# Running sums of the state-space stage: spread by transfers through memory in place of TensorE products

**Trace summary.** How to read it: one execution, slowest core, us unless ns; L and a number is a source line. 1 busy time by engine, 2 the same in 40 slices (tenths; PEclk the granted TensorE clock), 3 DMA queues, 4 the chain that set the end, 5 groups by cost and what they waited for, 6 DMA issues and landing times. The chain is left out here.

```text
span 1663.5 us, 28489 instructions
## 1 busy us (share of the span) xinstructions
PE 1648.9 (99%) x10928; PEld 1487.8 (89%) x10928; DVE 1319.7 (79%) x2204; ACT 1084.4 (65%) x1828; POOL 761.7 (46%) x456
## 2 busy tenths in 40 slices
PE   9999999999999999999999999999999999999997
PEld 8998889998888899999788988899999878898887
DVE  7978887495987878885896699778887689579795
ACT  7677665676765584776663776657577665388572
POOL 8631105872110367764674521057675466351113
PEclk9999999999999999999999999999999999999999
DMA  8445646542555555453355456455445335545552
GB/s 309 162 159 187 222 156 201 190 122 96 182 191 187 198 174 187 164 176 127 127 170 196 154 180 213 166 188 198 153 171 177 127 128 178 177 154 202 189 184 83
DMA packets 81239, 287.10 MB, mean 173 GB/s; under 512 B 9168, under 2 KB 9680, under 8 KB 80976
## 3 DMA queue, kind: packets, MB, share of 16 engines
q1 hardware_dynamic: 79776, 282.10, 49.7%
q10 hardware_dynamic: 1328, 3.18, 0.5%
HBM read 283.90 MB, written 1.05 MB: 171 GB/s over the span
## 5 line engine op out<-in xcount | busy, mean ns | idle before, releaser
L565 POOL TENSOR_TENSOR w_lo<-w_raw,w_hi 128x1024 fp32r<-128x1024 f32 (+2 forms) x239 | 566.7, 2390 | 347.8 <-ACT w_hi L1520 268.3
L1520 ACT ACTIVATE w_hi<-w_raw 128x1024 fp32r<-128x1024 f32 (+1 forms) x544 | 542.8, 1033 | 243.5 <-PE lin L800 152.0
L565 DVE TENSOR_TENSOR w_lo<-w_raw,w_hi 128x1024 fp32r<-128x1024 f32 (+1 forms) x305 | 436.7, 1436 | 35.1 <-ACT w_hi L1520 34.1
L798 PE MATMUL lin<-hid_pair,w_hi 128*128 128x256 f32 x1152 | 330.0, 286 | 0.0
L799 PE MATMUL lin<-hid_pair,w_hi 128*128 128x256 f32 x1152 | 325.9, 283 | 0.0
L800 PE MATMUL lin<-hid_pair,w_lo 128*128 128x256 f32 x1152 | 325.9, 283 | 0.0
L798 PEld LDWEIGHTS lin<-hid_pair,w_hi 128*128 128x128 f32 x1152 | 220.9, 192 | 2.2 <-issue 1.4
L799 PEld LDWEIGHTS lin<-hid_pair,w_hi 128*128 128x128 f32 x1152 | 221.0, 192 | 0.3
L800 PEld LDWEIGHTS lin<-hid_pair,w_lo 128*128 128x128 f32 x1152 | 220.9, 192 | 0.0
L574 POOL TENSOR_TENSOR hid_pair<-arena,hid_pair 128x256 fp32r<-128x256 f32 x64 | 56.5, 888 | 289.1 <-ACT std L1595 171.1
L819 PE MATMUL logit<-h_pair,w_hi 128*128 128x512 f32 x540 | 146.7, 392 | 0.0
(11 more groups left out here) (415 smaller groups left out, 3505.2 us busy)
## 6 DMA issues: line engine op xcount, KB each, us to landing
w_raw<-in_upA SPq DMA_DIRECT2D x112, 512.0 KB, 4.3
w_raw<-in_upB SPq DMA_DIRECT2D x64, 512.0 KB, 4.6
w_raw<-in_xbc SPq DMA_DIRECT2D x48, 512.0 KB, 4.1
w_raw<-in_dnA SPq DMA_DIRECT2D x32, 512.0 KB, 4.2
w_raw<-in_dnB SPq DMA_DIRECT2D x32, 512.0 KB, 3.8
w_raw<-in_z SPq DMA_DIRECT2D x32, 512.0 KB, 4.5
w_raw<-in_gates SPq DMA_DIRECT2D x32, 512.0 KB, 4.2
w_raw<-in_ps SPq DMA_DIRECT2D x32, 512.0 KB, 3.8
```

Source lines behind the costliest of these rows:

```text
L565: eng.tensor_tensor(w_lo[slab.slot][:, half, part], w_raw[slab.slot][:, half, part], w_hi[slab.slot][:, half, part].bitcast(F32), ALU.subt ...
L798: nc.tensor.matmul(out, lhs[0], rhs[0], start=first, stop=False)
L1520: nc.scalar.activation(w_hi[slab.slot][:, half, part], w_raw[slab.slot][:, half, part], ACT.Copy)\
```

**Old kernel.**

| what | before |
| --- | --- |
| time, median of 3 runs | 1665.13 us (1665.08 to 1666.09) |
| the profiled execution's own time | 1665.27 us, span 1663.5 us |
| TensorE busy | 1648.9 us, 99% of the span |
| VectorE busy | 1319.7 us, 79% |
| ScalarE busy | 1084.4 us, 65% |
| GpSimd busy | 761.7 us, 46% |
| 792 to 802 us (gates stage): TensorE, VectorE, ScalarE busy | 10.00, 8.98, 6.45 us |
| 812 to 822 us (gates stage): TensorE, VectorE, ScalarE busy | 10.00, 7.31, 7.95 us |
| granted TensorE clock, mean | 0.999 of full speed |

**Reference program.**

```python
def ssd_scan(xdt, adt, bm, cm):
    ...
    A_cs = jnp.cumsum(A, axis=-1)
    tril = jnp.tril(jnp.ones((SSD_CHUNK, SSD_CHUNK), dtype=bool))
    seg = A_cs[..., :, None] - A_cs[..., None, :]
    Lmat = jnp.exp(jnp.where(tril, seg, -jnp.inf))
    CB = jnp.einsum('bclgn,bcsgn->bcgls', Cc, Bc)
    y_diag = jnp.einsum('bcgls,bgecls,bcsgep->bclgep', CB, Lmat, X)
    ...
def mamba2_branch(z, xbc, dt_raw, conv_w, conv_b, dt_bias, a_log, d_skip, norm_w):
    xbc = jax.nn.silu(causal_dwconv_2(xbc, conv_w, conv_b))
    ...
    dt = jax.nn.softplus(dt_raw.astype(jnp.float32) + dt_bias.astype(jnp.float32))
    A = -jnp.exp(a_log.astype(jnp.float32))
    y = ssd_scan(xs * dt[..., None], dt * A, bm, cm) + xs * d_skip[:, None]
    y = y.reshape(bsz, seq, SSD_INNER) * jax.nn.silu(z.astype(jnp.float32))
    ...
def hybrid_mixer(h, w_in, ...):
    a = dsa_attention(q, k, v, qi, ki, wi)
    b = mamba2_branch(z, xbc, dt_raw, ...)
    merged = jax.nn.sigmoid(g_attn) * (a @ w_proj_attn) + jax.nn.sigmoid(g_ssd) * (b @ w_proj_ssd)
    return merged @ w_out
```

**Patch.** The running sums of all 32 heads are stored to a scratch array in memory once per layer. For every chunk one transfer, issued by ScalarE, reads its two rows (2 KB) and writes them to all 128 partitions of `sums`, which lies over `std` and holds two chunks. The broadcast products on TensorE, the three-part split of the sums and the one-hot matrix are gone. VectorE takes the minima from `sums` in four operations per chunk, by head and half, with the results in `logit`; ScalarE takes the exponential of a head in three operations, of which the middle one reads `sums`. The transfers of the next pair of chunks are issued behind the exponentials of the pair before. GpSimd's split of a gates slab waits for the minima where it waited for the broadcast products.

```diff
@@ -326,12 +326,10 @@
         s.xt_tr = sem("xt_tr")
         s.xt_copied = sem("xt_copied")
         s.a_exp = sem("a_exp")
-        s.cum_hi = sem("cum_hi")
-        s.cum_lo = sem("cum_lo")
-        s.cum_chain = sem("cum_chain")
+        s.cum_stored = sem("cum_stored")
         s.ssd_cb = sem("ssd_cb")
         s.ssd_cbm = sem("ssd_cbm")
-        s.ssd_abc = sem("ssd_abc")
+        s.cum_spread = [sem(f"cum_spread{i}") for i in range(2)]
         s.ssd_seg = sem("ssd_seg")
         s.ssd_exp = sem("ssd_exp")
         s.ssd_m = sem("ssd_m")
@@ -412,10 +410,8 @@
         eps = sb("eps", [P, 1])
         acc = sb("acc", [P, 2, 2, T])
         sil = std[:, :, T:2 * T]
+        sums = std[:, :, :].rearrange("p b (h t) -> p (b h) t", t=T)
         score = arena[:, 57 * T:66 * T].rearrange("p (b n) -> p b n", b=3)
-        cum_parts = sb("cum_parts", [P, T], BF16)
-        cum_mid = sb("cum_mid", [SH, T], BF16)
-        ident_b = sb("ident_b", [P, SH], BF16)
         dt_tok_sb = sb("dt_tok_sb", [P, 4 * SH])
         dt_tok = dt_tok_sb[:, :].rearrange("p (i t h) -> p i t h", i=2, t=2)
         neg_cum_sb = sb("neg_cum_sb", [P, 2 * SH])
@@ -717,8 +713,6 @@
 
             nc.gpsimd.memset(zeros, 0.0)
             nc.gpsimd.memset(eps[:, :], EPS)
-            nc.gpsimd.memset(cum_parts[:, :], 0.0)
-            nc.gpsimd.memset(ident_b[:, :], 0.0)
             nc.gpsimd.memset(u_pad[:, :, 0:CF_TAPS - 1], 0.0)
             nc.gpsimd.memset(cf_two[:, :, T + 29:T + 30], 0.0)
             nc.gpsimd.memset(t_pad[:, :, 0:SC_TAPS - 1], 0.0).then_inc(s.pads, 1)
@@ -774,7 +768,7 @@
 
                 def gates_weights(slab, n, j):
                     if n + 1 < XCH // 2:
-                        pool.wait_ge(s.ssd_abc, XCH * l + 2 * n + 4)
+                        pool.wait_ge(s.ssd_seg, XCH * l + 2 * n + 4)
                     split_lo(pool, slab.ahead(SPLIT_AHEAD), 0)
                     ssd_gate(2 * n, 0)
                     if 2 * n + 1 < XCH - 1:
@@ -1367,15 +1361,6 @@
                         mm = nc.tensor.transpose(stat[:, i * P:i * P + P], xbc[:, 4 * quarter + i, t * P:t * P + P], ident)
                     mm.then_inc(s.xt_tr, 1)
 
-                def running_sums(c):
-
-                    if c >= 2:
-                        pe.wait_ge(s.ssd_exp, SH * l + 2 * c - 2)
-                    for i in range(2):
-                        head = ident_b[:, 2 * c + i:2 * c + i + 1].to_broadcast([P, P])
-                        mm = nc.tensor.matmul(logit[:, 2 * (c % 2) + i, :], head, cum_parts[:, :], start=True, stop=True)
-                    mm.then_inc(s.ssd_abc, 1)
-
                 for u in range(4):
                     t, kv = u // 2, u % 2
                     if u < 3:
@@ -1400,11 +1385,6 @@
                                               start=(st == 0), stop=(st == t))
                     mm.then_inc(s.da_pv, 1)
                     by_token(2 * u)
-                    if u == 3:
-                        pe.wait_ge(s.a_exp, l + 1)
-                        pe.wait_ge(s.cum_lo, l + 1)
-                        running_sums(0)
-                        running_sums(1)
                     if u in (1, 2):
                         slab_products(slab_at("z", 2 * u + 1, l), operand, between=lambda: by_token(2 * u + 1))
                     else:
@@ -1439,11 +1419,7 @@
 
                 group_cb(0)
                 for m in range(XCH // 2):
-                    def next_sums():
-                        for c in (2 * m + 2, 2 * m + 3):
-                            if c < XCH:
-                                running_sums(c)
-                    wide_pair("gates", m, l, operand, next_sums)
+                    wide_pair("gates", m, l, operand)
                     if m == 0:
                         pe.wait_ge(s.xt_copied, 8 * l + 8)
                     head_outputs(2 * m)
@@ -1857,11 +1833,6 @@
             ffn(1, 4, lambda c: pcol2(0, "mix_g", c))
 
 
-            act.wait_ge(s.loaded_later, 64)
-            for i in range(3):
-                rows = slice(i * SH, (i + 1) * SH)
-                nc.scalar.activation(ident_b[rows, :], ident[rows, rows], ACT.Copy)
-
             def layer(l):
                 opening("qi", 2 + l, None, l)
                 nc.scalar.activation(small[0:SH, 40:41], pcol2(l, "a_log")[0:SH, :], ACT.Exp).then_inc(s.a_exp, 1)
@@ -1908,12 +1879,20 @@
                     slab_at("xbc", n, l).wait_released(act)
                     nc.scalar.activation(xbc[:, 2 * n:2 * n + 2, :], acc[:, n % 2, :, :], ACT.Silu).then_inc(s.xbc_silu, 1)
 
+                def spread_sums(c):
+
+                    rows = dram["sums"][l, 2 * c:2 * c + 2, :].unsqueeze(0).to_broadcast([P, 2, T])
+                    act.dma_start(sums[:, 2 * (c % 2):2 * (c % 2) + 2, :], rows).then_inc(s.cum_spread[c % 2], 16)
+
                 def xbc_conv(slab, n, j):
                     slab.wait_done(act)
                     if n == 1:
                         act.wait_ge(s.dt_chain, DT_LINKS * (l + 1))
-                        nc.scalar.activation(cum_parts[0:SH, :], dtb[0:SH, 2, :], ACT.Copy).then_inc(s.cum_hi, 1)
+                        act.dma_start(dram["sums"][l, :, :], dtb[0:SH, 2, :]).then_inc(s.cum_stored, 16)
                     if n == 3:
+                        act.wait_ge(s.cum_stored, 16 * (l + 1))
+                        spread_sums(0)
+                        spread_sums(1)
                         act.wait_ge(s.dt_tr, l + 1)
                         nc.scalar.activation(neg_cum_sb[:, :], tr[:, 2 * SH:4 * SH], ACT.Copy, scale=-1.0)
                         nc.scalar.activation(dt_tok_sb[:, :], tr[:, 0:4 * SH], ACT.Copy).then_inc(s.dt_tok, 1)
@@ -1938,9 +1917,10 @@
 
                     act.wait_ge(s.ssd_seg, XCH * l + c + 1)
                     for head in (2 * c, 2 * c + 1):
-                        nc.scalar.activation(decay[:, head % 4, 0:T], logit[:, head % 4, :], ACT.Exp, bias=neg_cum[:, 0, head:head + 1])
-                        nc.scalar.activation(decay[:, head % 4, T:T + P], decay[:, head % 4, T:T + P], ACT.Exp,
-                                             bias=neg_cum[:, 1, head:head + 1]).then_inc(s.ssd_exp, 1)
+                        for t, to, of in ((0, slice(0, P), logit[:, head % 4, 0:P]), (0, slice(P, T), sums[:, head % 4, P:T]),
+                                          (1, slice(T, T + P), logit[:, head % 4, P:T])):
+                            ins = nc.scalar.activation(decay[:, head % 4, to], of, ACT.Exp, bias=neg_cum[:, t, head:head + 1])
+                        ins.then_inc(s.ssd_exp, 1)
 
                 def z_silu(slab, n):
                     nc.scalar.activation(zs[:, 2 * n:2 * n + 2, :], lin[slab.bank][:, :, :], ACT.Silu)\
@@ -1963,6 +1943,9 @@
                     if u == 3:
                         ssd_decay(0)
                         ssd_decay(1)
+                        act.wait_ge(s.ssd_exp, SH * l + 4)
+                        spread_sums(2)
+                        spread_sums(3)
                     slab = slab_at("z", 2 * u + 1, l)
                     slab.wait_done(act)
                     z_silu(slab, 2 * u + 1)
@@ -1994,6 +1977,10 @@
                     if m < XCH // 2 - 1:
                         ssd_decay(2 * m + 2)
                         ssd_decay(2 * m + 3)
+                    if m < XCH // 2 - 2:
+                        act.wait_ge(s.ssd_exp, SH * l + 4 * m + 8)
+                        spread_sums(2 * m + 4)
+                        spread_sums(2 * m + 5)
                     done(slab_at("gates", m, l))
                     if m in (3, 5):
                         g = (m - 3) // 2
@@ -2583,8 +2570,6 @@
                         ins = ts(sc4[:, i, :], sc4[:, i, :], small[:, 32 + i:33 + i], None, ALU.mult)
                     ins.then_inc(s.da_p, 1)
 
-                cp = Chain(dve, s.cum_chain, 2 * l)
-
                 def xbc_taps(slab, n, j):
                     b = j % 2
                     dve.wait_ge(s.xbc_t0, 12 * l + n + 1)
@@ -2620,13 +2605,14 @@
 
                 def ssd_seg(c):
 
-                    dve.wait_ge(s.ssd_abc, XCH * l + c + 1)
+                    dve.wait_ge(s.cum_spread[c % 2], 16 * (XCH // 2 * l + c // 2 + 1))
                     if c >= 2:
+                        dve.wait_ge(s.ssd_exp, SH * l + 2 * c - 2)
                         dve.wait_ge(s.ssd_m, SH * l + 2 * c - 2)
-                    at = 2 * (c % 2)
-                    for t, out in ((1, decay[:, at:at + 2, T:T + P]), (0, logit[:, at:at + 2, 0:P])):
-                        cum_here = dt_tok[:, 1, t, 2 * c:2 * c + 2].unsqueeze(2).to_broadcast([P, 2, P])
-                        ins = tt(out, logit[:, at:at + 2, t * P:t * P + P], cum_here, ALU.min)
+                    for head in (2 * c, 2 * c + 1):
+                        for t in range(2):
+                            part = slice(t * P, t * P + P)
+                            ins = ts(logit[:, head % 4, part], sums[:, head % 4, part], dt_tok[:, 1, t, head:head + 1], None, ALU.min)
```

(7 more changed lines are left out.)

**Estimate beforehand.** The prediction took TensorE, busy for 99% of the span, as the bound: 7.2 us of broadcast products removed less about 2 us for lateness gives 5.2 us, hence 1660 us, between 1656.5 and 1669; faster by over 0.2% with 0.60.

**After the run.** Change in run time: +0.58%.

| | before | after |
| --- | --- | --- |
| time, median | 1665.52 us | 1674.66 us |
| ratio after to before, 95% interval | | 1.0058 (1.0046 to 1.0070) |
| span of the profiled execution | 1663.5 us | 1672.1 us |
| granted TensorE clock, mean | 0.999 | 0.996 |

What follows compares the result with a forecast made beforehand.

Steps and rivals of the forecast that it cites:

- TensorE loses the broadcast products: State-space stage: four broadcast products per pair of chunks leave TensorE, 0.45 us per group, eight groups in each of two layers, 7.2 us.
- Late minima have 3.3 us of room: Next pair's masked products end at about 802.93, head products reading them begin at 806.26, so a late start has 3.3 us.
- A transfer lands in about 3.1 us: Between exponentials and next minima, 4.8 us for two transfers; landing 3.1 us, so about in time or one or two late.
- Lateness piles up over six rounds: VectorE, nearly full in the state-space stage, can accumulate lateness over six rounds with a transfer in their loop; about 2 us off.
- The contrary case: Transfers land in 5 us, exponentials add 1: loop 9.5 us for TensorE's 7.5, kernel about 1675 us; slower given 0.18.
- The added minima and exponentials: ScalarE gets three exponentials per head for two, VectorE four minima per chunk for two; no time of their own subtracted.
- What is left of the 7.2 us comes through as gain: Whatever leaves TensorE's queue counts if other engines deliver on time; 7.2 less 2 leaves 5.2 us of gain.
- TensorE's 99%: The profile page has TensorE busy for 99% of the span, taken as the bound where the change acts.

**Why the prediction was wrong.**

It forecast 1660 us, faster, between 1656.5 and 1669; the kernel took 1674.66 us, slower. **The main cause: the transfer of the running sums lies in the loop from one pair's exponentials to the next pair's minima, lands too late there, and VectorE's wait for it reaches TensorE.** With every transfer issued one round earlier through a second pair of buffers, same bytes and same operations, the kernel took 1662.86 us, 11.8 us less than the change and 0.9985 of the kernel before (0.9976 to 0.9995). With the transfers left out of the loop it took 1662.77 us. (A round is one gates slab with the head products behind it; behind every second slab TensorE also makes the `C B` product of the next group of heads.)

- *TensorE loses the broadcast products, 0.45 us per group, 7.2 us in all.* Confirmed: each ordinary round is 0.49 us shorter than it was, the group in the stage before takes off 0.44, and the eight groups together 3.9 us per layer.
- *Late minima have 3.3 us of room, the gap between the masked products and the head products that read them.* This is the step that failed. The room was measured on one path only. On that path the critical round of the first layer, in which VectorE waited 2.06 and 0.50 us for its two transfers, would still have fitted; in the second layer, with 3.76 and 0.38 us, it would not. A second path starts from the same minima: VectorE's outputs of the current round stand behind them in its program order, and every second round TensorE's `C B` product for the next group waits for those outputs before it may write its bank. In the kernel before, that wait was already there, six times, 0.2 us at the longest: no room at all. After the change it came to 11.5 us in all, 4.4 us at the longest (1.5 us before), and it was longest ahead of each layer's third round, where VectorE's weight split (1.22 us in the first layer) stands between the late minima and the outputs as well.
- *A transfer lands in about 3.1 us, since a 256 KB load did.* Mis-sized: 32 transfers of 256 KB landed in 3.2 us at best, 4.2 as the median and 7.1 at worst. The two that mattered in the first layer took 4.9 and 6.1 us, with 1 MB of weights issued 0.6 us behind them; in the second layer 6.0 and 7.1, with the weights issued 0.1 us behind the first of them. Where the weights came 1.6 us behind, 9 us later in the first layer, they took 3.2 and 3.7 us, and VectorE did not wait. In the kernel before, the 3.1 us came from one set of four 256 KB loads; the set that loads `x` took 4.8.
  The Trainium skill, page "DMA: Bandwidth & Descriptors", section "Anatomy of one DMA — SWDGE (gpsimd) path", gives a fit of 2.0 us plus the bytes at 436 GB/s for transfers issued from GpSimd, an estimate of 2.6 us for 256 KB. The 3.2 us at best here (issued from ScalarE's queue) lie above it and the measurement decides. The Trainium skill's same page, section "Issuing engines are not separate DMA queues", says that DMAs started by the scalar, sync or gpsimd engine run on the same 16 DMA engines and interleave; the slower landings beside weights (4.9 and 6.1 us for 3.2 and 3.7) agree.
- *Lateness piles up over six rounds, about 2 us are lost.* It did not pile up: five of the first seven rounds of the first layer gained about 0.5 us each. One round in each layer lost most of it at a stroke, 4.27 us in the first and 5.29 in the second, counted net of its own 0.49. Where the sum took off 2 us, the transfers in the loop cost 11.8.
- *Not foreseen: the clock.* The stall in each layer was followed by about 3.4 us at 0.50 of TensorE's clock, the lower of its two levels (1.2 for 2.4 GHz); it was 0.50 from 802 to 805 us in the first. Products that are 0.23 us apart at the upper level were 0.43 apart; 3.4 us at half speed do the work of 1.7. So some 1.7 us of each layer's loss is the stall's echo, and it goes away with the stall: with the transfers a round earlier the granted clock was 0.999 over the span, as before.
- *The contrary case, 1675 us.* Its time was nearly met, and by luck. Its landing of 5 us was about right, but it assumed 9.5 us for six rounds of each layer, and five of the first layer's first seven took the 7.1 or 7.9 us that TensorE needs; nor were longer exponentials a cause.
- *The added minima and exponentials are no term of the sum.* In the kernel before they cost nothing: with them put in there, broadcast products and all, it took 1666.29 us, ratio 1.0004 (0.9994 to 1.0013). Putting the old number back into the changed kernel gained nothing (1674.54 us): the transfers of the critical round then left 0.7 us earlier, together with the weights, and landed after 7.1 us in place of 5.5.
- *What is left of the 7.2 us comes through as gain.* It doesn't: even with the transfers out of the way only 2.8 us of the 7.7 that TensorE was relieved of came through. Of 3.9 us per layer, 2.3 go to new delays, nearly all of them waits for VectorE, which was nearly full: 1.0 in the seventh round, 0.3 at the end of the gates stage and 1.0 at the first products of the second projection. TensorE's 99% had hidden that VectorE was close behind it. With the former number of minima and exponentials as well, the kernel took 1661.15 us (0.9973, 0.9963 to 0.9984), and the 1.0 in the seventh round fell to under 0.6; how much of the rest is VectorE's slowing beside GpSimd was not tried.

**What to carry to other kernels.**

Before work moves off the bounding engine onto a transfer, write down the loop it enters (last reader of the buffer, issue, landing, next user), and compare it with the round, with the landing time taken from transfers that have the usual traffic beside them; if it isn't clearly shorter, give the transfer a second buffer and issue it a round earlier. When a wait is added to an in-order engine, look for room not only on the path that needs the data but on everything that stands behind the wait in that engine's order: if the bounding engine already waits for any of it, if only 0.2 us as here, there is no room. A stall of a few microseconds on TensorE may cost more than its length, since the clock granted afterwards can be the lower one: here stalls of 3.2 and 4.2 us were each followed by 3.4 us at 0.50.

**What was not expected of the hardware.**

Two 512 KB halves of weights and two 256 KB transfers that left within 0.5 us of each other took 6.9 and 7.1 us to land, as medians; two transfers with the weights 1.6 us behind took 3.2 and 3.7. With the former minima and exponentials put back the transfers left 0.7 us earlier, which was no help: the weights left earlier as well.

VectorE's masked products take longer beside GpSimd. Timeline of the changed kernel, VectorE, two masked products each time, the first without GpSimd at work (it is idle from 782 to 788 us), the second beside its weight split and product:

```profile
785.23 1.83 DVE L2641 TENSOR_TENSOR arena<-sq,arena 128x768 f32<-128x768 f32 x2
...
791.78 3.45 DVE L2641 TENSOR_TENSOR arena<-sq,arena 128x768 f32<-128x768 f32 x2
```

The pair takes 3.45 us for 1.83, and both inputs lie in SBUF. The Trainium skill, page "GPSIMD Engine Reference", section "Specifications", says that GpSimd shares its SBUF interfaces with VectorE, with contention for VectorE instructions that have two SBUF inputs; these rows agree. The eight minima, which read one tensor, from SBUF, and write PSUM, took 2.13 us without GpSimd beside them (at 787.50) and 2.12 us with it (at 831.81).
